# State-space output: the backward diagonal columns are added onto the forward ones on VectorE, and four products per head take the place of six

## What was changed

The list of products per head is shortened from six blocks to four. Blocks of the same tile that meet in output columns are first added together. After the multiplication VectorE waits for its own results, adds a 16-column block on 16 partitions, and adds two blocks of 128 columns on 128 partitions in one instruction; only then is the head signalled as ready. TensorE reads 816 columns per head where it read 1088.

```diff
+Y_COLS = [(0, 0, T2, 528), (1, 0, P, 0), (1, P, T2, 384), (2, 0, T2, 816)]
...
                 for m, lo, hi in ((P, 0, 800), (META, 800, 1088)):
                     sg = SEG[n % 3][0:m, lo:hi]
-                    ins = V.tensor_tensor(sg, sg, CBM[0:m, lo:hi], ALU.mult)
-                ins.then_inc(S("w_ready"), 1)
+                    v.do(V.tensor_tensor(sg, sg, CBM[0:m, lo:hi], ALU.mult))
+                v.sync()
+                ends = SEG[n % 3][0:META, 1072:1088]
+                V.tensor_tensor(ends, ends, SEG[n % 3][0:META, 800:816], ALU.add)
+                both = SEG[n % 3][:, 384:672].rearrange("p (a n) -> p a n", n=P + META)[:, :, 0:P]
+                V.tensor_tensor(both, both, SEG[n % 3][:, P:3 * P].rearrange("p (a n) -> p a n", n=P), ALU.add).then_inc(S("w_ready"), 1)
...
-                for i, (d, st, lo, hi, at) in enumerate(SSD_COLS):
+                for i, (st, lo, hi, at) in enumerate(Y_COLS):
                     n = P if st < 2 else META
                     for b in range(2):
                         h = 2 * (pr % 2) + b
                         mm = T.matmul(ps[HD * b:HD * b + HD, 4 + pr % 2, lo:hi], XNAT[0:n, st, HD * h:HD * h + HD],
                                       SEG[(2 * pr + b) % 3][0:n, at:at + hi - lo],
-                                      start=(i == 0), stop=(i == len(SSD_COLS) - 1))
-                        if i == len(SSD_COLS) - 1:
+                                      start=(i == 0), stop=(i == len(Y_COLS) - 1))
+                        if i == len(Y_COLS) - 1:
                             mm.then_inc(S("y_psum"), 1)
```

## What the kernel has to compute

```python
def ssd_mixer(xs, Bm, Cm, dt_f, dt_b, z, conv_w, conv_b, dt_bias, A_log, D_skip, norm_g):
    ...
    y = (direction(dt_f, dt_bias[0], A_log[0], False)
         + direction(dt_b, dt_bias[1], A_log[1], True)
         + D_skip.astype(jnp.float32)[:, None] * xh.astype(jnp.float32))
    y = y.reshape(b, L, SSD_WIDTH).astype(xs.dtype)
    return rmsnorm(y * jax.nn.silu(z), norm_g)
```

## The kernel as it stood

| | us |
|---|---|
| median of 3 runs (lowest, highest) | 2268.86 (2267.65, 2269.37) |
| the profiled execution, and its span | 2268.41, 2266.7 |
| TensorE busy over the span (weight loads) | 2235.3 (2174.8) |
| VectorE, ScalarE, GpSimd busy over the span | 1547.3, 1082.4, 415.4 |
| VectorE busy from 1360 to 1380 us | 17.58 of 20 |
| ScalarE busy from 1360 to 1380 us | 12.79 of 20 |
| granted TensorE clock, mean | 0.997 |

### One profiled run, no edit

One profiled execution on the slowest core, in us unless ns is written; L12 is line 12 of the kernel. 1 busy time (PEld: TensorE's weight loads), 2 busy tenths in 40 slices (PEclk: granted clock), 3 DMA queues, 4 the chain that ended last, 5 costly groups with the idle time before them and its releaser, 6 DMA issues.

```text
span 2266.7 us, 43103 instructions
## 1 busy us (share of the span) xinstructions
PE 2235.3 (99%) x18446; PEld 2174.8 (96%) x18446; DVE 1547.3 (68%) x2611; ACT 1082.4 (48%) x1625; POOL 415.4 (18%) x340
## 2 busy tenths in 40 slices
PE   7999999999999999999999999999999999999998
PEld 7999999999999999999999988999999999999998
DVE  5556655664565567669899988898746447777554
ACT  4345555644544455343333666554535444444443
POOL 7010000000000000088777300570001001010000
PEclk9999999999999999999999999999999999999999
DMA  9665445656556555555555556565555545555652
GB/s 235 175 123 177 149 149 154 187 167 186 186 186 186 186 186 169 160 166 178 158 168 174 178 174 176 155 192 174 182 169 168 167 145 168 152 150 169 205 185 94
DMA packets 379119, 385.88 MB, mean 170 GB/s; under 512 B 14309, under 2 KB 372197, under 8 KB 378741
## 3 DMA queue, kind: packets, MB, share of 16 engines
q1 hardware_dynamic: 374288, 377.99, 54.5%
q0 software_dynamic: 2896, 3.76, 1.5%
q10 hardware_dynamic: 1744, 1.38, 0.2%
HBM read 380.72 MB, written 4.12 MB: 170 GB/s over the span
## 4 chain that ended last, share of the span: by engine, by line
PE 89%; DVE 8%; ACT 1%; issue 1%; DMA 1%; POOL 0%; SPq 0%; ACTq 0%; DVEq 0%
PE ps L448 27%; PE ps L450 26%; PE ps L449 26%; DVE ps L1784 2%; PE ps L2538 1%; DVE wlo L401 1%; PE ps L2358 1%; PE ps L2587 1%; PE ps L2375 1%; DMA raw<-in_w_in_dram 1%; PE ps L2607 1%; PE ps L2567 0%; PE ps L2394 0%; ACT whi L394 0%; DVE op_lo L525 0%
## 5 line engine op out<-in xcount | busy, mean ns | idle before, releaser
L448 PE MATMUL ps<-op_hi,whi 128*128 128x256 f32 (+1 forms) x5440 | 1569.5, 289 | 10.1 <-POOL wlo L401 4.5
L450 PE MATMUL ps<-op_hi,wlo 128*128 128x256 f32 (+1 forms) x5440 | 1551.3, 285 | 0.0
L449 PE MATMUL ps<-op_lo,whi 128*128 128x256 f32 (+1 forms) x5440 | 1548.3, 285 | 0.0
L394 ACT ACTIVATE whi<-raw 128x1024 fp32r<-128x1024 f32 (+1 forms) x688 | 722.6, 1055 | 885.8 <-PE ps L450 861.0
L448 PEld LDWEIGHTS ps<-op_hi,whi 128*128 128x128 f32 x5440 | 1026.7, 189 | 28.3 <-issue 19.6
L450 PEld LDWEIGHTS ps<-op_hi,wlo 128*128 128x128 f32 x5440 | 1027.8, 189 | 0.0
L449 PEld LDWEIGHTS ps<-op_lo,whi 128*128 128x128 f32 x5440 | 1025.6, 189 | 0.4 <-issue 0.2
L401 DVE TENSOR_TENSOR wlo<-raw,whi 128x1024 fp32r<-128x1024 f32 x554 | 668.0, 1222 | 449.1 <-ACT whi L394 448.1
L401 POOL TENSOR_TENSOR wlo<-raw,whi 128x1024 fp32r<-128x1024 f32 x134 | 326.8, 2447 | 1068.5 <-ACT whi L394 1068.2
L1784 DVE SCALAR_TENSOR_TENSOR ps<-arena,param_cols,ps 128x257 f32<-128x257 f32 (+6 forms) x448 | 183.3, 488 | 0.4
L1475 DVE SCALAR_TENSOR_TENSOR arena<-arena,nslopes,ps 128x128 f32<-128x128 f32 (+1 forms) x64 | 23.7, 412 | 50.0 <-PE ps L2358 49.1
(11 more groups left out here) (396 smaller groups left out, 1454.8 us busy)
## 6 DMA issues: line engine op xcount, KB each, us to landing
raw<-in_e_w_in_dram SPq DMA_DIRECT2D x96, 1024.0 KB, 5.4
raw<-in_w_in_dram SPq DMA_DIRECT2D x84, 1024.0 KB, 5.2
raw<-in_o_w_in_dram SPq DMA_DIRECT2D x64, 1024.0 KB, 5.9
raw<-in_e_w_out_dram SPq DMA_DIRECT2D x32, 1024.0 KB, 5.7
raw<-in_w_out_dram SPq DMA_DIRECT2D x16, 1024.0 KB, 5.6
raw<-in_w_ple_gate_dram SPq DMA_DIRECT2D x16, 1024.0 KB, 5.7
raw<-in_o_w_out_dram SPq DMA_DIRECT2D x16, 1024.0 KB, 5.7
arena<-cum_rows SPq DMA_DIRECT2D x16, 544.0 KB, 6.2
```

What stands on the lines that cost most here:

```text
L394: nc.scalar.activation(half_view(whi[c % 2], c, n), half_view(raw[c % RING], c, n), ACT.Copy).then_inc(hi_ready, 1)
L448: nc.tensor.matmul(o, wh, xh, start=(i % cpp == 0 and k == 0), stop=False)
L449: nc.tensor.matmul(o, wh, xl, start=False, stop=False)
L450: mm = nc.tensor.matmul(o, wl, xh, start=False, stop=(i % cpp == cpp - 1 and k == 7))
```

## On the chip

Run time stayed within half a per cent, up by 0.36%.

| | before | after |
|---|---|---|
| median, us (lowest, highest) | 2268.56 (2267.65, 2269.37), 6 runs | 2276.75 (2275.56, 2277.59), 6 runs |
| ratio, 95% interval | | 1.0036 [1.0025, 1.0047] |
| profiled execution, its span, us | 2268.41, 2266.7 | 2277.43, 2275.7 |

The kernel became 8.2 us slower, 0.36%.

What follows compares the result with a forecast made beforehand. VectorE was to replace TensorE as the limit of the sixteen pairs: 5.6 us over seven periods plus 1.8 us in the first pairs, less 0.44 us of slack, about +7 us, for 2275.8 us (range 2270.5 to 2281.0).

Steps and rivals of the forecast that it cites:

- VectorE becomes the limit: Sixteen pairs: VectorE's 18.3 us per two pairs, plus 2.0, less 0.5, gives 19.8 us, 0.8 us more than before.
- the wait for the exponentials: VectorE's 0.71 us wait per two pairs, mostly filled by the later work, so 0.5 us comes off its period.
- the wait of 1.01 us for ScalarE's copies: VectorE's wait for the copies of C.B stays at 1.01 us, since they start only after VectorE's masks.
- The adds' price: VectorE's added work per head: 0.5 us, or 2.0 us per two pairs, of which 256 columns cost about 0.33 us.
- The small add: The smaller of VectorE's two adds per head, put at about 0.1 us.
- the wait for its own results: VectorE's wait for its own results in each head, put at under 0.1 us.
- TensorE saves 0.6 us of 2.18 us a pair: TensorE's products, with fewer columns, save 0.6 us a pair; its two-pair period could fall by 1.2 us to 17.8 us.
- The first pairs add 1.8 us: Where the chain is already on VectorE, about four heads at 0.5 us, less what waits swallow, add 1.8 us.
- 0.44 us of slack: VectorE weighed a pair's second head 0.44 us before TensorE took it; this comes off the added time.
- Seven turns at 0.8 us: Over seven periods of two pairs, 0.8 us more each adds 5.6 us.
- The way to the other side: Adds cost 0.25 us a head, hidden in VectorE's idle time; TensorE stays the limit: 2264 us; faster by over 0.2%: 0.08.

## Afterwards

### Why the prediction was right

Forecast were 2275.8 us, 7 us more than 2268.86, because VectorE would become the limit of the sixteen pairs; 2276.75 us were measured.

The main cause: the two adds and the wait before them occupy VectorE for 0.53 us more per head, 2.1 us per two pairs, while it had only 1.4 us of idle time there that could be filled (0.69 us of waiting for TensorE and 0.71 us of waiting for ScalarE's exponentials, of which 0.53 were used). VectorE's own turn of two pairs is now 19.81 us where TensorE set 19.00. The adds alone, with all six products kept, cost 7.9 us; four products without the adds gained 3.9 us; the whole change cost 8.2 us.

- *VectorE becomes the limit, and two pairs take 19.8 us where they took 19.00.* Right, and the main term: 19.81 us were measured. The terms behind it were close: 0.5 us a head forecast, 0.53 measured; the wait for the exponentials went from 0.71 to 0.17 us (0.5 us forecast); the wait of 1.01 us for ScalarE's copies stayed, as forecast, because they start only when VectorE's masks are done.
- *The adds' price, estimated from the multiplication, which holds VectorE for 1.27 us for 1088 columns.* The forecast put 256 columns at 0.33 us (by proportion alone it would be 0.30): the next instruction started 0.34 us after the add did (1361.45 to 1361.79). The small add, put at 0.1 us, held VectorE for 0.09 us, and the wait for its own results, put under 0.1 us, cost 0.11 us (the next instruction came 1.38 us after the multiplication's start, not 1.27). The Trainium skill, "VectorE: DVE Perf Modes", section on the TRN2 errata, gives (N+151)/0.96 ns for a float32 tensor-tensor add, which it has measured at 512 and 2048 columns. Worked out from it, as an estimate, that makes 424 ns for 256 columns and 174 ns for 16. The trace has 0.41 us and 0.16 us: nearly in agreement. But this is the duration of one instruction; what it adds to a queue that is never empty is the distance between starts, which is shorter.
- *TensorE saves 0.6 us of 2.18 us a pair.* It saved 0.50: the products took 1.68 us in the chain of waits of the kernel without the adds, and their rows went from 2.25 to 1.75 us. This error cost nothing, since TensorE no longer sets the pace. Without the adds the four products made the kernel 3.9 us faster; with the adds, going from six products to four changed 2276.9 to 2276.8 us, within the spread.
- *The first pairs add 1.8 us, less 0.44 us of slack.* The second pair's products started 1.5 us later (2.78 us, less 1.24 us that this execution was already late before the pairs). The sum of 1.4 us was nearly right, but by luck, as two of its terms were off and made up for each other. The waits there swallowed 0.6 us and not 0.2: VectorE had waited 0.56 us for an exponential before its second head, and this wait vanished. And there was no slack to come off: TensorE had started that pair at 1298.85 us, 0.13 us after VectorE had finished its head (1298.72), and it does so with the change too (1301.50 and 1301.63).
- *Seven turns at 0.8 us, 5.6 us.* The steady turns, from pair 5 to pair 13, added 0.82 us each. All seven, from pair 1 to pair 15, added 6.7 us, because two of them had something that the prediction had no term for. In the first, TensorE ran at half its clock after a wait of 2.03 us, and VectorE's turn took 20.63 us. Before the last, VectorE waited 0.33 us for a late DMA, and its turn took 20.24 us; in the kernel before, it had waited 0.80 us for the same DMA, and TensorE, which set the pace, still took 19.06 us for that turn. After pair 15's start the shorter products gave back 0.5 us. Measured over the pairs: 1.5 + 6.7 - 0.5 = 7.7 us, of the forecast 7. The other 0.5 us of the 8.2 between the medians are less than the spread of the executions with the change (2275.56 to 2277.59 us) and were not traced.
- *The way to the other side*, adds of 0.25 us a head that hide in idle time so that TensorE stays the limit, would have needed half of the price that was measured.
- What was not foreseen is where TensorE would wait. Most of its new idle time is not at the products but before the transposes of x (1.18 us a turn, against 0.37 us for a head), because these use the bank that `y_tile` frees, and VectorE gets to `y_tile` later. With the same added work placed after the signal the kernel took 2276.8 us as well: the queue's total counts, not which result comes first.

### What to carry to other kernels

Before work is moved from TensorE to VectorE in a pipelined stage, write VectorE's own turn without its waits for TensorE, add the new instructions by the distance between starts, and compare it with TensorE's turn after the saving. Only a wait that new work can fill counts as room; a wait that is a chain through VectorE itself (its masks, then ScalarE's copies, then the multiplication) is none. Here the room was 1.2 us by the recorded waits, 1.3 us from start to start (0.76 and 0.54), and the work 2.1 us per turn, so the turn grew by 0.8 us. The saving on the engine that had been the limit was lost almost entirely: with the adds in place it was worth 0.09 us of 1.0 us a turn.

### What the runs showed of the hardware

TensorE's granted clock fell to half, 1.2 of 2.4 GHz, after a short wait in the middle of dense work. In the kernel after the change TensorE waited 2.03 us for the second pair's head:

```profile
1301.63 2.28 PE L2543 MATMUL ps<-arena 128*64 128x272 f32 x16 [2.03 <-DVE arena L1904]
```

The windows around it (time, PE, PEld, DVE, ACT, POOL, clock, DMA share, GB/s):

```profile
1300.00:1302.00 2.00, 0.37 (x4) 0.29 (x6) 1.97 (x5) 1.38 (x5) 0.00 (x0) 1.00 0.65 141
1302.00:1304.00 2.00, 2.00 (x17) 0.87 (x13) 1.67 (x7) 0.24 (x2) 0.00 (x0) 0.65 0.68 193
1304.00:1306.00 2.00, 2.00 (x9) 2.00 (x10) 1.32 (x2) 1.52 (x6) 0.00 (x0) 0.50 1.00 354
...
1308.00:1310.00 2.00, 2.00 (x14) 1.96 (x13) 2.00 (x8) 1.59 (x5) 0.00 (x0) 0.64 0.00 0
1310.00:1312.00 2.00, 2.00 (x19) 2.00 (x17) 1.97 (x5) 1.59 (x3) 0.00 (x0) 1.00 0.67 102
```

TensorE worked without a gap through the slow stretch, and it came late to the transposes of x. ScalarE waited 0.71 us for these and came late to its exponentials, and VectorE waited 0.92 us for them, not 0.17:

```profile
1314.51 1.35 DVE L1899 TENSOR_TENSOR arena<-arena 128x800 f32<-128x800 f32 x2 [0.92 <-ACT arena L1101]
```

By the difference of these two waits it costs about 0.75 us in this execution, an estimate. VectorE's turn there took 20.63 us (1304.68 to 1325.31), against 19.90 us for the same turn of the kernel with the adds and six products (1305.63 to 1325.53), whose clock stayed at 1.00. Over the six executions the shortest (2275.56 us) had a mean clock of 0.997, and the four of 2276.7 us and more had 0.995. The mean doesn't say where the clock fell, though: the profiled execution with the adds and six products had 0.995 as well, with no fall in the pairs. The kernel with the added work after the signal showed the fall twice in the pairs, each time after a wait for `y_tile`: of 2.18 us at 1307.7 us and of 1.99 us late in the pairs, around which the windows are

```profile
1424.00:1428.00 4.00, 2.01 (x16) 1.79 (x15) 3.95 (x14) 1.71 (x3) 0.00 (x0) 0.98 0.95 312
1428.00:1432.00 4.00, 4.00 (x22) 3.84 (x21) 3.97 (x10) 3.87 (x10) 0.00 (x0) 0.59 0.02 6
```

Its single executions spread from 2274.63 to 2280.08 us, with mean clocks of 0.997 and 0.994 at the two ends. The regular waits of 1.18 us in every turn did not lower the clock (1.00 from 1352 to 1391.6 us), nor did one of 1.52 us in the kernel with the adds and six products. The Trainium skill, "TensorE: Matmul & The Clock Gate", Part 1, says of the clock gate that in three kernels it was seen at half and at full rate only, with no steps between. The traces of the pairs agree: windows stand at 0.50 and at 1.00, and the values between, 0.65 and 0.64, belong to the windows in which the clock changes. Which idle pattern makes it fall was not isolated here.

A wait of VectorE for its own last result cost 0.11 us: without it the next instruction started 0.07 us before the recorded end of the multiplication (1.27 us after the start of one that lasted 1.34), with it 0.04 us after that end. The Trainium skill, "VectorE: DVE Perf Modes", section "The DRAIN you can't avoid", says that in a chain of eight copies a semaphore after each one costs nothing extra. These rows, with float32 tensor-tensor instructions and a wait of the next one for it, differ, and for them the measurement decides.
